# Streaming 144 instead of 256 columns of the band matrix in the pooled averages

**Profile.** How to read it: one execution, slowest core, us unless ns; L and a number is a source line. 1 busy time by engine, 2 the same in 40 slices (tenths; PEclk the granted TensorE clock), 3 DMA queues, 4 the chain that set the end, 5 groups by cost and what they waited for, 6 DMA issues and landing times.

```text
span 1193.4 us, 14697 instructions
## 1 busy us (share of the span) xinstructions
PE 1184.6 (99%) x5728; PEld 983.0 (82%) x5728; DVE 915.4 (77%) x1143; ACT 674.9 (57%) x814; POOL 165.1 (14%) x169
## 2 busy tenths in 40 slices
PE   9999999999999999999999999999999999999997
PEld 8777888888888888888888888888899888888886
DVE  7788798878778798877798878645567666988884
ACT  7775656666547666654566554545333545666552
POOL 2100132210200132210132120000000000222200
PEclk9999999999999999999999999999999999999999
DMA  9434565547333565556455565745544454555540
GB/s 340 174 135 156 184 243 188 183 176 277 121 132 120 198 217 183 190 186 228 155 191 190 190 211 196 283 161 202 188 166 162 156 176 172 189 205 180 189 175 35
DMA packets 32728, 220.91 MB, mean 185 GB/s; under 512 B 3761, under 2 KB 4273, under 8 KB 7058
## 3 DMA queue, kind: packets, MB, share of 16 engines
q1 hardware_dynamic: 32514, 219.77, 51.5%
q10 hardware_dynamic: 144, 0.20, 0.0%
HBM read 218.91 MB, written 1.05 MB: 184 GB/s over the span
## 4 chain that ended last, share of the span: by engine, by line
PE 99%; issue 0%; DVE 0%; ACT 0%; POOL 0%; POOLq 0%; DVEq 0%; ACTq 0%
PE ps L259 30%; PE ps L261 30%; PE ps L260 30%; PE ps L264 5%; PE ps L267 3%; DVE h L406 0%; DVE AR L2579 0%; DVE st L1812 0%; DVE AR L1830 0%; ACT AR L2570 0%; POOLq L134 0%; POOL st L395 0%; POOL state L1546 0%; ACT yh L1862 0%; DVE st L1817 0%
## 5 line engine op out<-in xcount | busy, mean ns | idle before, releaser
L218 DVE SCALAR_TENSOR_TENSOR wlo<-raw,whi 128x2048 fp32r<-128x2048 f32 x160 | 366.4, 2295 | 115.2 <-ACT whi L211 88.0
L211 ACT CAST whi<-raw 128x2048 fp32r<-128x2048 f32 x162 | 310.0, 1914 | 194.8 <-PE ps L261 193.5
L259 PE MATMUL ps<-whi,xh 128*128 128x512 f32 x1040 | 410.1, 394 | 0.0
L261 PE MATMUL ps<-whi,xl 128*128 128x512 f32 x1040 | 405.3, 390 | 0.0
L260 PE MATMUL ps<-wlo,xh 128*128 128x512 f32 x1040 | 405.3, 390 | 0.0
L259 PEld LDWEIGHTS ps<-whi,xh 128*128 128x128 f32 x1040 | 195.2, 188 | 45.7 <-issue 1.4
L261 PEld LDWEIGHTS ps<-whi,xl 128*128 128x128 f32 x1040 | 195.2, 188 | 42.0
L260 PEld LDWEIGHTS ps<-wlo,xh 128*128 128x128 f32 x1040 | 195.4, 188 | 38.4
L259 PE MATMUL ps<-whi,yh 128*128 128x512 f32 x344 | 137.9, 401 | 0.0
L261 PE MATMUL ps<-whi,yl 128*128 128x512 f32 x344 | 134.4, 391 | 0.0
L260 PE MATMUL ps<-wlo,yh 128*128 128x512 f32 x344 | 133.9, 389 | 0.0
(11 more groups left out here) (256 smaller groups left out, 1382.3 us busy)
## 6 DMA issues: line engine op xcount, KB each, us to landing
raw<-in_w SPq DMA_DIRECT2D x198, 1024.0 KB, 4.8
raw<-in_w SPq DMA_DIRECT2D x4, 512.0 KB, 7.3
h<-in_x SPq DMA_DIRECT2D x4, 256.0 KB, 5.1
raw<-in_w SPq DMA_DIRECT2D x4, 256.0 KB, 4.7
AR<-in_b_pw SPq DMA_DIRECT2D x1, 1024.0 KB, 4.7
AR<-in_gate_bias SPq DMA_DIRECT2D x1, 1024.0 KB, 7.2
AR<-in_dft SPq DMA_DIRECT2D x1, 864.0 KB, 7.9
AR<-in_rmask SPq DMA_DIRECT2D x1, 768.0 KB, 9.1
```

Source lines behind the costliest of these rows:

```text
L211: e.copy(whi[:, v % S, :], raw[:, v % R, :]).then_inc(*sig.up("hi", v))
L218: e.scalar_tensor_tensor(out=wlo[:, v % S, :], in0=raw[:, v % R, :], scalar=1.0, in1=whi[:, v % S, :].bitcast(F32), op0=ALU.mult, op1=ALU. ...
L259: e.matmul(o, ah, bh, start=start, stop=False, skip_group_check=skip)
L261: return e.matmul(o, al, bh, start=False, stop=stop, skip_group_check=skip)
```

**Old kernel.**

- median of 3 runs: 1194.79 us (1194.41 to 1194.8)
- profiled execution: time, span: 1195.18 us, 1193.4 us
- mean granted TensorE clock: 0.999
- PE busy: 1184.6 us (99% of the span), 5728 matmuls
- PE weight loads busy: 983.0 us (82%)
- VectorE busy: 915.4 us (77%)
- ScalarE busy: 674.9 us (57%)
- GpSimd busy: 165.1 us (14%)

**Computes.**

```python
def multiscale_pool(p, w_group, scale):
    b, s, _ = p.shape
    pf = p.astype(jnp.float32).reshape(b, s, POOL_GROUPS, POOL_GROUP_DIM)
    cs = jnp.concatenate([jnp.zeros((b, 1, POOL_GROUPS, POOL_GROUP_DIM), jnp.float32),
                          jnp.cumsum(pf, axis=1)], axis=1)
    t = jnp.arange(s, dtype=jnp.float32)
    outs = []
    for g, w in enumerate(POOL_WINDOWS):          # (2, 4, 8, 16)
        cs_g = cs[:, :, g]
        shifted = jnp.pad(cs_g[:, : s + 1 - w], ((0, 0), (w - 1, 0), (0, 0)))
        count = jnp.minimum(t + 1.0, float(w))[None, :, None]
        outs.append((cs_g[:, 1:] - shifted) / count - pf[:, :, g])
    pooled = jnp.stack(outs, axis=2)
    mixed = jnp.einsum("bsgc,gcd->bsgd", pooled, w_group.astype(jnp.float32))
    return (mixed.reshape(b, s, POOL_WIDTH) * scale.astype(jnp.float32)).astype(p.dtype)
```

**Modification.** For the first 128 tokens, the product with the band matrix streams columns 0 to 143 in place of 0 to 255. The widest window is 16 tokens, so token 127 reaches column 142 at most; the columns from 144 on are zero in these rows of the matrix. The PSUM columns 144 to 255 of each block are then written by the product of the last 128 tokens alone.

```diff
             for c in (2 * g, 2 * g + 1):
                 o = 256 * (c % 2)
                 cols = slice(P * c, P * c + P)
-                mm(e, ps[b][:, o:o + 256], vn[:, 0, cols], pm[:, g, 0:256], start=c % 2 == 0, stop=False, skip=True)
+                mm(e, ps[b][:, o:o + 144], vn[:, 0, cols], pm[:, g, 0:144], start=c % 2 == 0, stop=False, skip=True)
                 last = mm(e, ps[b][:, o + 128:o + 256], vn[:, 1, cols], pm[:, g, 256:384], start=False, stop=True, skip=True)
             last.then_inc(*banks.full("pooled", g))
```

**After the run.** About level: a run takes 0.12% less time than it did.

With 144 columns the kernel takes 1193.32 us (median; 1192.65 to 1193.66), against 1194.72 us for the kernel before in the same comparison. The ratio is 0.9988, with a 95% interval of 0.9982 to 0.9993: 1.40 us or 0.12% faster. This is clear of the spread, and within the 0.2% that the prediction counted as the same.

The account below looks back on a forecast made before the run. TensorE's matmuls were taken to bound the kernel: four shortened records save 0.37 us in a group, four groups about 1.5 us (0.12%), with nothing added. Forecast 1193.3 us, range 1192.6 to 1194.8 us.

Parts of the forecast that it names:

- the 0.2% that the prediction counted as the same: Whole kernel: a time within 0.2% of the kernel before, given a chance of 0.92.
- The bound: Pooled groups: TensorE's matmuls bound the kernel, chain 99% PE, one group 1.31 us; what is cut there leaves the path.
- The size: Pooled groups: roughly 0.85 ns a column, 144-column record about 0.12 us, 0.37 us saved per group, about 1.5 us in all.
- Weights that come just in time: Rival: split weights come just in time behind the gate quarters, TensorE gives part or all back, 1194.8 us; no separate chance.
- Weight loads that set the pace: Rival in pooled groups: loads of 190 ns pace the shortened records, all sixteen gain only 0.4 us; no separate chance.
- A slower kernel through shifted work: After a group: shifted ScalarE and VectorE work delays a weight split, TensorE stalls, 1198 us; slower by over 0.2%: chance 0.04.

**Why the prediction was right.**

The main cause of the measured outcome is the number of columns that TensorE streams in sixteen records of the pooled products: eight float32 products of the first 128 tokens, two in each of the four groups of channels, and each shows as two records in the profile. The change cut each record from 256 to 144 columns and from 0.215 to 0.12 us, and since the chain that ended last is TensorE's for 99% of the span, the 1.5 us cut there arrive at the end: 1194.72 us became 1193.32.

**The bound.** The prediction said that TensorE's matmuls bound the kernel at this place, so that a shorter group is a shorter kernel. This held. The four groups, each of eight records, shrank in the chain from 1.31 to 0.93 us, 1.51 us in all, and the time from the first group to the last matmul shrank by 1.59. With the first tokens' product left out altogether, the groups were 3.48 us shorter than before and the kernel 3.60 us faster (1191.34 against 1194.94 us).

**The size.** The prediction took the distance between starts of records, not their length: 0.215 us for 256 columns and 0.11 for 128, about 0.85 ns for a column, and so 0.12 for 144 columns and 1.5 us in all. The trace after shows 0.12 us. With the first tokens' product issued five times, the kernel took 1208.64 us at 256 columns and 1201.33 at 144: 7.31 us for five copies, 1.46 for one. A reader who had taken the records' lengths would have found about the same difference (382 and 288 ns, 0.09 us), but would have put the cost of a record at 1.8 times (256 columns) to 2.4 times (144 columns) what it is.

**Weights that come just in time.** The prediction named this rival: if the split weights behind the groups were ready no sooner, TensorE would wait and give the gain back, 1194.8 us. It did not happen: TensorE's waits are the same three, 1.4, 0.6 and 0.6 us, in the kernels before and after, and all lie before the changed stage. With the first tokens' product left out, 3.48 us less in the groups gave 3.60 us in time; with it issued five times at 256 columns, 13.8 us more in the groups gave 13.70.

**Weight loads that set the pace.** If loads of 0.19 us set the pace, the change would have gained 0.4 us only. The prediction held against this rival that the narrow records, of 128 columns, already stood 0.11 us apart. The conclusion was right: 144 columns did reach 0.12 us. But taking one price per column from two widths was sound only because 144 lies between them. With 16 columns in place of 144 a group still took 0.89 us, 0.11 for a record on average, so the narrow width that the price was read from lies at a floor or very near to it. That it gave the same price as 256 columns is in part luck: 128 columns at the 0.84 ns of the wide records are 0.108 us, which happens to be about the floor. For a cut below 128 columns the same reckoning would have failed: it gave 1191.5 us for 16 columns, and the kernel took 1193.12.

**A slower kernel through shifted work.** The prediction allowed 1198 us for a late weight split behind the groups. The changed kernel does not show it: no wait of TensorE was added, and the stretch from the end of the last group to the last matmul took 383.86 us, against 383.95 before.

**What to carry to other kernels.**

Where one engine's chain is the whole span and its records overlap, price a cut by the distance from record to record in that stretch, at widths on both sides of the new one, and multiply by the count: here 16 × 0.09 us gave the measured 1.4 us. Look for a floor before cutting further: with 16 columns of plain float32 in place of 144 the records with 128 x 128 weights still took 0.11 us on average, so the change took nearly all that narrower streaming could give. An effect near the spread of the runs is made plain by issuing the disputed operation several times at both sizes, where the difference grows with the count (7.31 us for five).

**What the runs showed of the hardware.**

A plain float32 product runs as two records, each of 0.215 us for 256 columns, 0.84 ns a column, at a granted clock of 1.00 in the stretch of the groups (780 to 802 us). In the products of the weights split into high and low parts, a record of 512 columns takes 0.23 us in the chain, 0.45 ns a column. With two records a column of the plain float32 product costs 1.68 ns, nearly four times one pass of the split product. The Trainium skill, "Perfetto Trace Analysis", section "Engine Utilization", halves the output rate for what it calls FP32_LOW_HIGH. The 0.84 against 0.45 ns are near that factor; no row here names the mode of these records.

Not expected in this clearness was how flat the floor is: eight records of 16 and 128 columns took 0.89 us, eight of 144 and 128 took 0.93, and records of 2 columns in the kernel before start 0.11 us apart too.
